# An encoder layer on one core: differential units with two transpose banks and two output banks, latent masks filled in by VectorE, and the stores at the decode tile in another order

### Which function is being tuned?

```python
def mla_core(q_nope, q_pe, k_nope, k_pe, v, mask):           # 8 heads, 64 + 32 dims
    s = (jnp.einsum('bqhd,bkhd->bhqk', q_nope, k_nope)
         + jnp.einsum('bqhr,bkr->bhqk', q_pe, k_pe)).astype(jnp.float32) * MLA_SCALE
    if mask is not None:
        s = jnp.where(mask, s, -jnp.inf)
    p = jax.nn.softmax(s, axis=-1).astype(v.dtype)
    return jnp.einsum('bhqk,bkhd->bqhd', p, v)

def diff_core(q, k, v, lam, mask):                           # 4 heads, two maps of 64 dims each
    s = jnp.einsum('bqhcd,bkhcd->bchqk', q, k).astype(jnp.float32) * DIFF_SCALE
    if mask is not None:
        s = jnp.where(mask, s, -jnp.inf)
    p = jax.nn.softmax(s, axis=-1)
    a = (p[:, 0] - lam * p[:, 1]).astype(v.dtype)
    return jnp.einsum('bhqk,bkhe->bqhe', a, v)
...
        q_chunk = (i * QBLOCK + jnp.arange(QBLOCK)) // CHUNK     # CHUNK = 64, QBLOCK = 128
        mask = key_chunk[None, :] <= q_chunk[:, None]
```

### What was edited?

It has three parts. First, in differential units the half tiles of transposes go to banks 4 and 5 (short steps: bank 5, decode steps: bank 4), both halves are transposed and copied before the values of the present step, the outputs alternate between banks 6 and 7, and the values wait for the output copy of two steps ago. Scores of short steps move from banks 5 and 7 into banks 0 and 1, or 2 and 3 where the step before is short too. Second, in latent units VectorE writes -3.0e38 over the 64 x 64 hidden scores in PSUM before it takes the row maxima, and TensorE's mask matmuls stay in differential units alone. Third, in the projection of the decode tile TensorE transposes tile 7's queries (and ScalarE copies them) before the fifth part of the projection rather than after it, and SyncE issues tile 7's late stores ahead of tile 8's early ones.

```diff
-WO_FROM, SIX_FROM = 6, STEPS_M + 5
+WO_FROM = 6
...
-        self.o_bank = 6 if self.diff else 6 + self.p
+        self.o_bank = 6 + self.p
 
     def bank(self, m, c):
 
         if self.big:
             return 2 * m + c
-        if self.diff and self.r == 8:
-            return m
-        if self.n >= SIX_FROM:
-            return (5, 7)[m]
         return m if Step(self.n - 1).big else 2 + m
...
     def late(self, m, half):
 
-        return half == 1 if self.diff else m == 1 and self.big
+        return m == 1 and self.big
 
     def turn_bank(self, m, half):
-        if self.diff:
-            return 4
-        return 4 + half if self.big else 4 + m
+        if self.big:
+            return 4 + half
+        return 4 + m if not self.diff else 4 if self.last else 5
...
             def body1(t, p):                       # SyncE
                 if is_tile(t + 1, NT) and not (isinstance(t, int) and t == 0):
                     load_x(t + 1, 1 - p)
+                if isinstance(t, int) and t == NT:
+                    store_late(t - 1, 1 - p)
+                    store_early(t, p)
+                    return
                 if is_tile(t, NT):
                     store_early(t, p)
...
                 if is_tile(t + 1, NT):             # TensorE; ScalarE's copy moves in the same way
                     xT_of(t + 1, q)
+                early = isinstance(t, int) and t == NT
+                if early:
+                    turn_q(t - 1, q)
                 if cur:
                     z_of(t, p, 4)
-                if prev:
+                if prev and not early:
                     turn_q(t - 1, q)
...
                 need(pe, S["exp_done"], SCORES_BEFORE[a.n])
-                if a.n == SIX_FROM:
-                    pe.wait_ge(S["om_done"], STEPS_M)
-                    pe.wait_ge(S["pT_hi"], turned(STEPS_M - 1)[1])
...
                             mm = pe.matmul(ps[0:R, a.bank(m, c), 0:k1 - k0], hqr[a.hp][rope, q], kpe[rope, k0:k1],
-                                           start=False, stop=a.last or c < a.big)
-                            if a.last:
+                                           start=False, stop=True)
+                            if c == a.big:
                                 mm.then_inc(S["s_made"], 1)
-                if not a.last:
+                if a.diff and not a.last:
                     c, end = int(a.big), a.keys - 512 * a.big
                     for m in range(2):
-                        half = slice(DD * m, DD * (m + 1)) if a.diff else slice(ROPE * (2 * c + m), ROPE * (2 * c + m + 1))
+                        half = slice(DD * m, DD * (m + 1))
                         pe.matmul(ps[:, a.bank(m, c), end - 64:end], hidden[half, :], const[half, C_ONE:C_ONE + 64],
                                   start=False, stop=True).then_inc(S["s_made"], 1)
...
-                if a.n <= STEPS_M:
+                if a.n - 2 < STEPS_M:
                     need(pe, S["om_done"], a.n - 1)
                 else:
-                    pe.wait_ge(S["od_done"], a.n - STEPS_M)
+                    pe.wait_ge(S["od_done"], a.n - 1 - STEPS_M)
...
+                    if not a.diff and not a.last:
+                        end = a.keys - 512 * a.big
+                        ch(v.memset(ps[0:64, a.bank(m, int(a.big)), end - 64:end], NEG))
                     v.tensor_reduce(nmax[a.p][0:R, m:m + 1], sc, AX.X, ALU.max, negate=True).then_inc(S["max_done"], 1)
```

More of the change, by code:

```diff
@@ L1157, in body1 @@
                     xT_copy(t + 1, q)
+                early = isinstance(t, int) and t == NT
+                if early:
+                    qT_copy(t - 1, q)
                 if cur:
                     keep(t, p, 4)
-                if prev:
+                if prev and not early:
                     qT_copy(t - 1, q)
```

### Where does the old version spend its time?

How to read it: one execution, slowest core, us unless ns; L and a number is a source line. 1 busy time by engine, 2 the same in 40 slices (tenths; PEclk the granted TensorE clock), 3 DMA queues, 4 the chain that set the end, 5 groups by cost and what they waited for, 6 DMA issues and landing times. The chain is left out here.

```text
span 1292.6 us, 16664 instructions
## 1 busy us (share of the span) xinstructions
PE 1135.1 (88%) x5833; PEld 761.5 (59%) x5833; DVE 492.6 (38%) x1134; ACT 345.2 (27%) x837; POOL 267.8 (21%) x363
## 2 busy tenths in 40 slices
PE   5799999999399999877877999639999999999955
PEld 4588888888156666555656877524444444444422
DVE  2422222221145555556543788741121222121238
ACT  2312222222134444556542222101111111111112
POOL 0100000000015632233322343220111111111113
PEclk9799999999689999999987999859999999999978
DMA  8612222222657031241002211155999999988455
GB/s 271 201 39 84 84 83 83 83 75 65 154 147 242 19 78 62 86 133 40 23 1 71 82 66 66 34 191 209 351 336 337 341 323 313 322 312 307 162 215 207
DMA packets 166385, 203.44 MB, mean 157 GB/s; under 512 B 34928, under 2 KB 135920, under 8 KB 166320
## 3 DMA queue, kind: packets, MB, share of 16 engines
q1 hardware_dynamic: 156528, 184.71, 43.6%
q0 software_dynamic: 9792, 17.88, 3.7%
HBM read 172.25 MB, written 46.02 MB: 169 GB/s over the span
## 5 line engine op out<-in xcount | busy, mean ns | idle before, releaser
L1015 PE MATMUL ps<-wgu,hgT 128*128 128x512 f32 x512 | 227.6, 598 | 1.5 <-DVE hgT L1679 1.5
L1015 PEld LDWEIGHTS ps<-wgu,hgT 128*128 128x128 f32 x512 | 95.7, 192 | 110.8 <-issue 110.8
L719 PE MATMUL ps<-w_in_sb,xT 128*128 128x512 f32 (+2 forms) x360 | 133.8, 372 | 9.6 <-DVE w_in_rest L1421 9.6
L1492 DVE TENSOR_REDUCE nmax<-ps 128x1 f32<-128x1024 f32 (+5 forms) x144 | 98.0, 721 | 100.8 <-PE ps L856 94.2
L719 PE MATMUL ps<-w_in_sb,xTl 128*128 128x512 f32 (+2 forms) x360 | 128.7, 358 | 0.0
L719 PE MATMUL ps<-w_in_rest,xT 128*128 128x512 f32 (+2 forms) x360 | 127.8, 355 | 0.0
L1033 PE MATMUL ps<-wdn,hidT 128*128 128x512 f32 x256 | 115.3, 593 | 1.1 <-DVE hidT L1691 1.1
L840 PE MATMUL ps<-hk,hq 64*128 64x512 f32 (+4 forms) x416 | 88.2, 527 | 28.7 <-ACT pr L1196 16.0
L1196 ACT ACTIVATE pr<-ps,nmax 128x1024 f32<-128x1024 f32 (+5 forms) x144 | 101.9, 715 | 41.3 <-DVE nmax L1492 28.5
L1824 POOL TENSOR_TENSOR rsum<-psums,const 128x2 f32<-128x2 f32 (+1 forms) x72 | 61.0, 847 | 246.4 <-ACT pr L1196 246.1
L1685 DVE TENSOR_TENSOR hid<-sil,ps 128x256 f32<-128x256 f32 x32 | 13.5, 421 | 206.7 <-ACT sil L1313 206.7
(11 more groups left out here) (192 smaller groups left out, 1833.1 us busy)
## 6 DMA issues: line engine op xcount, KB each, us to landing
wgu<-in_w_exp_gate SPq DMA_DIRECT2D x32, 1024.0 KB, 7.6
wgu<-in_w_exp_up SPq DMA_DIRECT2D x32, 1024.0 KB, 10.6
wdn<-in_w_exp_down SPq DMA_DIRECT2D x32, 1024.0 KB, 13.6
yy<-pair_d SPq DMA_DIRECT2D x8, 1024.0 KB, 12.3
w_in_raw<-in_w_in SPq DMA_DIRECT2D x3, 2048.0 KB, 11.0
x_in<-in_x_prompt SPq DMA_DIRECT2D x8, 512.0 KB, 3.4
w_raw<-in_w_out SPq DMA_DIRECT2D x1, 4096.0 KB, 13.1
xr<-in_x_prompt SPq DMA_DIRECT2D x8, 512.0 KB, 3.4
```

Of the source, the lines that this page charges most:

```text
L719: mm = pe.matmul(ps[:, bank, 0:n], x[p][:, k, :].bitcast(F32R), w[:, k, c0:c0 + n].bitcast(F32R), start=k == 0 and i == 0, stop=k == KD - ...
L1015: mm = pe.matmul(ps[:, p, :], hgT[p][:, k, :], wgu[w][:, k, :], start=k == 0, stop=k == KD - 1)
L1492: v.tensor_reduce(nmax[a.p][0:R, m:m + 1], sc, AX.X, ALU.max, negate=True).then_inc(S["max_done"], 1)
```

### How long did it take before?

| what | before |
|---|---|
| median of three runs, us | 1289.8 |
| the profiled execution: its own time / span, us | 1294.53 / 1292.6 |
| TensorE busy, us (share) | 1135.1 (88%) |
| VectorE / ScalarE / GpSimd busy, us | 492.6 / 345.2 / 267.8 |
| granted clock, mean | 0.938 |
| TensorE busy from 310 to 360 us | 28.35 of 50 |
| TensorE busy from 400 to 440, 440 to 480, 480 to 520 us (latent units) | 38.74, 38.72, 38.72 of 40 |
| TensorE busy from 520 to 560, 560 to 600, 600 to 640 us (differential units) | 32.92, 30.70, 32.29 of 40 |

### Did it help?

The kernel now needs 1.5% less time.

| | before | after |
|---|---|---|
| median, us (each of four runs) | 1290.35 (1288.44 to 1294.62) | 1270.96 (1269.53 to 1276.59) |
| ratio, 95% interval | | 0.9853 (0.9815 to 0.9892) |
| profiled execution: its own time / span, us | 1294.53 / 1292.6 | 1270.90 / 1269.1 |
| TensorE / VectorE busy, us | 1135.1 / 492.6 | 1124.9 / 503.2 |
| first scores of attention start at, us | 355.18 | 348.51 |

The last four lines are worked out from the starts of the score matmuls in the two traces; a unit is the distance between the scores of one step and those of the same step nine steps on, and it is called undisturbed when TensorE's granted clock was 1.00 all through it.

The account below looks back on a forecast made before the run. TensorE was taken to bound attention, standing still for a DMA between projection and attention. Stores 6 us, masks 7 and banks 7 net made about 20 us together, hence 1270 us, between 1257 and 1284.

Parts of the forecast that it names:

- The stores: Between projection and attention: tile 7's query store goes out some 6 us sooner and everything behind moves along; 6 us gained.
- The masks: In latent units: mask matmuls cost TensorE 10.5 us of busy time; moving them to VectorE gains 7 us of that.
- at little overlap: In latent units: the mask matmuls' 10.5 us of busy time lies in nearly saturated stretches, hardly overlapping other work.
- the chain through VectorE: Latent scores, maximum, exponential: fills and their waits add perhaps 0.5 us a step, missing matmuls take off 0.3.
- The banks: In differential units: second output bank removes 9.7 us of waits, earlier second halves shorten 3.8 and more; 7 us net.
- The price of the moved scores: In differential units: the wait for exponentials, 9.3 us, grows about 0.4 us in some 16 short steps, 6 to 7 us.

### Why was the prediction right on the sum and wrong on two of its three terms?

**The outcome and its main cause.** The change made the kernel 19.4 us faster (1290.35 to 1270.96 us) where 1270 was forecast. Most of it, 13.5 us, comes with the bank part alone (1276.9 us), and nearly all of that from one piece: the second half of the transposed probabilities no longer stands behind the values. The bank part also moves the scores of short steps to other banks, to free the banks that it doubles. With these scores moved and only the output banks doubled, the kernel took 1295.4 us; with the scores moved and only the transpose banks doubled, so that both halves are turned before the values, 1279.0 us. (Some 6 of these 16.4 us are dips in TensorE's clock that the second kernel does not have.) In units of nine steps, all at a granted clock of 1.00, the account closes: 34.97 us before, 0.4 more for the moved scores, 0.6 less for the second output bank, 3.1 less for the second transpose bank with its early second half, 31.65 with all three. (The bank and the earlier place were changed together; what either would do alone is not shown.) The late second half held the exponentials up. They write into a buffer of probabilities whose last reader is the second half's transpose. Two steps of the kernel before, from one long step's scores to the next long step's (timeline: start, duration, instruction, idle before):

```profile
570.74 1.77 PE L840 MATMUL ps<-hk,hq 64*128 64x512 f32 x8
...
574.04 0.63 PE L689 MATMUL ps<-const,pr 128*128 128x128 f32 x4
...
574.75 1.01 ACT L1196 ACTIVATE pr<-ps,nmax 128x896 f32<-128x896 f32 x1 [0.86 <-PE ps L689]
...
576.99 0.28 ACT L1071 ACTIVATE pT<-ps 128x128 f32<-128x128 f32 x1
...
577.36 2.02 PE L886 MATMUL ps<-hv,pT 128*128 128x128 f32 x16 [1.25 <-ACT pT L1071]
...
579.31 1.56 PE L840 MATMUL ps<-hk,hq 64*128 64x512 f32 x8
```

The same two steps after:

```profile
557.80 1.77 PE L840 MATMUL ps<-hk,hq 64*128 64x512 f32 x8 [0.44 <-ACT pr L1199]
...
559.67 1.09 PE L689 MATMUL ps<-const,pr 128*128 128x128 f32 x8
...
560.98 1.01 ACT L1199 ACTIVATE pr<-ps,nmax 128x896 f32<-128x896 f32 x1
...
562.13 0.70 PE L840 MATMUL ps<-hk,hq 64*128 64x256 f32 x4 [0.47 <-ACT pr L1199]
...
563.10 1.95 PE L886 MATMUL ps<-hv,pT 128*128 128x128 f32 x16
...
564.98 1.56 PE L840 MATMUL ps<-hk,hq 64*128 64x512 f32 x8
```

Before, ScalarE's exponential of the long step starts only when the late second half (574.04) has ended, after 0.86 us of waiting for it, 4.01 us behind the start of the scores. The copy that the values need stands behind two such exponentials in ScalarE's program and starts at 576.99 us, though the last transpose had ended at 576.10. So TensorE waits again, 1.25 us, and the two steps take 8.57 us. After, both halves are turned at once, the exponential starts 3.18 us behind the scores, and the values find their copy; 7.18 us, although the short step's scores now wait 0.47 us where they waited for nothing.

The Trainium skill ("Perfetto Trace Analysis", Identifying Performance Opportunities) says that the same gap repeating on the engine that should be saturated can mean too little PSUM for the next tile. This case agrees: the stop of 1.25 us before the values came back as 1.26 us in each of the next two units, with the short steps' scores moved it stood at 1.24 us before these scores instead, in every unit, and in the kernel after it is down to 0.47 us. But the bank that paid most was not the one named by the largest row of waits, the 9.7 us for the output copy.

**The stores, forecast 6 us: right in size and direction.** The step was that tile 7's query store goes out earlier and all behind it moves along. The first scores came at 348.5 instead of 355.2 us, 6.7 us earlier. In the seven profiled kernels with the stores as before they came between 352.0 and 356.3 us, 354.4 on average, which makes it 5.9. The store itself went out 9.1 us earlier, where some 6 us had been forecast, so not all of its lead reached the scores. The stores were not run alone; the median with the bank part alone is 5.9 us above that of the whole change, which leaves that much for stores and masks together.

**The masks, forecast 7 us: the step that failed was "at little overlap".** The prediction took 10.5 us of busy time for time that TensorE would give back, less a third. (Its own guess for the chain through VectorE, 0.5 us a step longer by the fills and 0.3 shorter by the missing matmuls, would have made a loss.) Filled in by VectorE alone, the masks made no measurable difference (1292.0 against 1290.4 us, ratio 0.9992 to 1.0036), and a latent unit went from 41.82 to 41.65 us, 0.7 us over four units. Leaving the masks out altogether gave 0.83 us a unit, so eight mask steps of a unit cost TensorE about 0.1 us each, 3.3 us over four units and not 10.5; the kernel without them took 2.9 us less (1287.5 us). On a long step the time from the rotary matmuls to the transposes is the same with and without them, 1.06 us. The fills then took 0.66 us a unit back; each puts its maximum off by 0.15 us. The Trainium skill says in "Perfetto Trace Analysis", Identifying the Most-Contended Engine, that the busy share of matmuls is not a good measure of how close a kernel is to the limit, because pipelined instructions look smaller in the trace. This case agrees that busy time is no measure of cost, but here it errs the other way: 0.33 us of records stand for 0.00 to 0.17 us of time.

**The banks, forecast 7 us: undersized, and its credit misplaced.** The prediction made the second output bank the main gain, from its 9.7 us of waits, and the early second half a small one, from 3.8 us of waits for transposed copies and some more. It was the reverse: the output bank is worth 1.8 us in the stage on top of the transpose banks, and its waits fell to 2.2 us in the kernel that only moved the short steps' scores and gave it no bank at all. The stage shrank by 16.2 us in the profiles. Of these, 12.7 are the shorter pattern: 3.33 us in each of three full units and 2.69 in the part of a fourth up to its last scores (30.33 to 27.64 us). The other 3.5 us are dips to half clock in before that after does not have. All three profiled kernels with two transpose banks hold a granted clock of 1.00 in this stage; the kernel before has 0.96, that with the scores moved 0.93, that with two output banks as well 0.94, and the two with only the latent masks changed 0.96 and 0.98. The prediction had no term for the clock.

**The price of the moved scores, forecast 6 to 7 us: its direction right, its size only by the clock.** The step was that each of some 16 short steps waits about 0.4 us longer. Moved alone, the scores cost 5.6 us (1296.0 against 1290.4 us). But at a granted clock of 1.00 a unit grew by only 0.4 us in all (34.97 to 35.35), about 1.5 us in the stage or 0.1 us a short step; another 3.3 us of the stage are dips in the clock, which the kernels with both transpose banks do not have. The waits for exponentials grew by 11.0 us in the whole change (9.3 to 20.3), but most of that is not added time: those waits stand where other waits stood.

**The sum.** 6 + 7 + 7 = 20 met 19.4 because the masks were overrated by about as much as the banks were underrated. The number was good by luck; two of its three reasons were not.

### What carries over to other kernels?

A row of waits says where an engine stood, not what held the loop: ask of each late instruction what overwrites the buffer that it reads, and follow that through the program order of the engine that writes it. For matmuls, read what they cost from start to start with and without them, not from their busy time; in this kernel two small ones behind larger ones cost between nothing and 0.17 us. And before a duty moves to another engine, ask whether that engine stands in the chain that sets the pace: here the fills gave back four fifths of what the matmuls had cost.

### What was not expected of the hardware?

Four records of mask matmuls with 32 rows and 64 columns, 0.33 us long, added 0.00 us behind eight rotary matmuls of 512 and 384 columns and 0.17 us behind four of 256. Why the long step hides them whole is not shown by a run.

The granted clock of the differential stage sorts the kernels: 1.00 throughout in the three with both transpose banks, 0.93 to 0.98 in the five others, each with two to six dips towards 1.2 GHz. Behind the stage's first steps, TensorE's longest stop is 1.34 us in the first group and 1.68 us in the second. That shorter stops keep the clock up is the likely reading, but it stays a reading. No run changed the clock by itself, and in before one stop of 1.68 us had a dip behind it while two others, in the units ahead, had none. How many dips a kernel gets is therefore partly chance, and the undisturbed units are the safer measure.
